# Attention probabilities divided on GpSimd ahead of the transposes, and a maximum taken in two parts

**Profiler page.** The page is one execution under the profiler, slowest core; times in us unless marked ns, Lnnn a source line. Parts: engine busy times, 40 slices in busy tenths (PEclk is TensorE's granted clock), DMA queues, the critical chain, the costliest instruction groups (busy, mean ns, idle before and its releaser), DMA issues.

```text
span 2991.6 us, 57456 instructions
## 1 busy us (share of the span) xinstructions
PE 2854.0 (95%) x24887; PEld 2452.8 (82%) x24887; DVE 1162.6 (39%) x1811; ACT 1038.8 (35%) x1779; POOL 1046.0 (35%) x721
## 2 busy tenths in 40 slices
PE   6998999988999999999999999899999999999999
PEld 5888888866788888899999878788787788878887
DVE  3854442345711123422222377444235722242223
ACT  4543222245622223422222265332226532333223
POOL 3335543302133332322222223455420344434443
PEclk8999999999999999999999999999999999999999
DMA  7224332200022232222222131322210034323332
GB/s 256 62 62 147 116 100 73 60 19 9 4 64 64 78 99 57 64 64 64 65 63 64 57 99 43 115 88 83 86 46 4 23 96 134 109 81 96 99 99 78
DMA packets 306027, 230.89 MB, mean 77 GB/s; under 512 B 25265, under 2 KB 277617, under 8 KB 304881
## 3 DMA queue, kind: packets, MB, share of 16 engines
q1 hardware_dynamic: 299152, 202.48, 22.7%
q0 software_dynamic: 3776, 17.91, 1.7%
q10 hardware_dynamic: 2848, 6.82, 0.6%
HBM read 216.17 MB, written 11.98 MB: 76 GB/s over the span
## 4 chain that ended last, share of the span: by engine, by line
PE 89%; DVE 4%; issue 2%; ACT 2%; DMA 1%; SPq 1%; POOL 1%; ACTq 0%; DVEq 0%; POOLq 0%
PE ps L484 20%; PE ps L486 20%; PE ps L485 20%; PE ps L642 6%; PE ps L596 3%; PE ps L617 2%; PE ps L634 2%; PE ps L523 1%; PE ps L972 1%; PE ps L500 1%; PE ps L950 1%; DVE stat L1813 1%; PE ps L502 1%; PE ps L922 1%; PE ps L501 1%
## 5 line engine op out<-in xcount | busy, mean ns | idle before, releaser
L2259 POOL TENSOR_TENSOR wl<-wring,wh 128x1024 fp32r<-128x1024 f32 (+1 forms) x310 | 720.6, 2326 | 1339.3 <-ACT wh L1338 1334.8
L484 PE MATMUL ps<-hh,wh 128*128 128x496 f32 (+2 forms) x2168 | 769.3, 355 | 6.9 <-DVE R L2106 3.5
L486 PE MATMUL ps<-hh,wl 128*128 128x496 f32 (+2 forms) x2168 | 758.9, 350 | 0.0
L485 PE MATMUL ps<-hl,wh 128*128 128x496 f32 (+2 forms) x2168 | 758.6, 350 | 0.0
L484 PEld LDWEIGHTS ps<-hh,wh 128*128 128x128 f32 x2168 | 408.7, 189 | 65.2 <-issue 6.3
L1338 ACT ACTIVATE wh<-wring 128x1024 fp32r<-128x1024 f32 (+1 forms) x310 | 305.8, 987 | 447.7 <-PE ps L486 424.4
L485 PEld LDWEIGHTS ps<-hl,wh 128*128 128x128 f32 x2168 | 409.1, 189 | 52.8 <-issue 3.4
L486 PEld LDWEIGHTS ps<-hh,wl 128*128 128x128 f32 x2168 | 408.5, 188 | 49.9
L484 PE MATMUL ps<-fh,wh 128*128 128x496 f32 (+2 forms) x744 | 262.8, 353 | 0.0
L486 PE MATMUL ps<-fh,wl 128*128 128x496 f32 (+2 forms) x744 | 262.8, 353 | 0.0
L485 PE MATMUL ps<-fl,wh 128*128 128x496 f32 (+2 forms) x744 | 262.8, 353 | 0.0
(11 more groups left out here) (321 smaller groups left out, 4347.2 us busy)
## 6 DMA issues: line engine op xcount, KB each, us to landing
wring<-in_w_ffn SPq DMA_DIRECT2D x128, 512.0 KB, 3.5
wring<-in_w_in SPq DMA_DIRECT2D x110, 512.0 KB, 3.6
wboth<-in_w_mod SPq DMA_DIRECT2D x80, 512.0 KB, 6.6
wring<-in_w_branch SPq DMA_DIRECT2D x32, 256.0 KB, 2.6
wring<-in_w_out SPq DMA_DIRECT2D x16, 512.0 KB, 4.0
x_store<-R POOLq DMA_DIRECT2D x2, 3072.0 KB, 9.0
R<-x_store POOLq DMA_DIRECT2D x2, 3072.0 KB, 11.0
wring<-in_w_in SPq DMA_DIRECT2D x16, 256.0 KB, 3.7
```

Of the source, the lines that this page charges most:

```text
L484: mm(ps[:, t0:t1], ahk, rh[:, k, t0:t1], start=(k == 0), stop=False)
L485: mm(ps[:, t0:t1], ahk, rl[:, k, t0:t1], start=False, stop=False)
L486: last = mm(ps[:, t0:t1], alk, rh[:, k, t0:t1], start=False, stop=(k == kn - 1))
L2259: G.tensor_tensor(slot_view(wl, n % NSPL, l, name, i), w, slot_view(wh, n % NSPL, l, name, i).bitcast(F32), ALU.subtract)\
```

**Timings so far.**

| what | value |
| --- | --- |
| median of three runs | 2988.04 us (2988.01 to 2989.48) |
| the profiled execution's own time | 2993.4 us |
| its span | 2991.6 us |
| busy, TensorE / VectorE / ScalarE / GpSimd | 95% / 39% / 35% / 35% |
| attention of layer 0 and of layer 1, about | 627 to 820 us and 2243 to 2380 us |
| inverse-sum products (L622) in one item, layer 1 | 0.39 us |
| maximum (L1813) of 768, 512, 256 columns, mean | 953, 692, 418 ns |
| exponential (L1137) of 768, 512, 256 columns, mean | 896, 691, 470 ns |
| reading its sum, mean | 199 ns |
| reciprocal of two sums (L1818), output product (L1827), mean | 155, 285 ns |
| evacuation by VectorE (L1834), 512 columns, mean | 685 ns |
| copy of the inverse sums by ScalarE (L1149), mean | 273 ns |

**Computes.**

```python
def gqa_attend(q, k, v):                      # A
    s = jnp.einsum('bqhgd,bkhd->bhgqk', q, k).astype(F32) * (q.shape[-1] ** -0.5)
    p = jax.nn.softmax(s, axis=-1).astype(v.dtype)
    o = jnp.einsum('bhgqk,bkhd->bqhgd', p, v)
...
        # B, a block of 128 queries
        s_loc = jnp.einsum('bqhd,bqkhd->bhqk', qi, kg).astype(F32) * scale + rpb_flat[:, bi].astype(F32)[None]
        s_ctx = jnp.einsum('bqhd,bchd->bhqc', qi, kc).astype(F32) * scale
        p = jax.nn.softmax(jnp.concatenate([s_loc, s_ctx], axis=-1), axis=-1).astype(v.dtype)
        return (jnp.einsum('bhqk,bqkhd->bqhd', p[..., :nk], vg)
                + jnp.einsum('bhqc,bchd->bqhd', p[..., nk:], vc))
```

**Modification.** The broadcast inverse sums and their copy go. VectorE takes the two reciprocals of item p in turn p, each after its exponential; GpSimd then multiplies each probability tile by its inverse sum in place, and the transposes wait for that; the output is a plain copy. In A latent items the maximum is taken over the 512 latent columns, then over the 256 context columns, and the two are combined.

```diff
--- before.py
+++ after.py
@@ -223,7 +223,6 @@
         gsig = r(S0 + 6144, 2, TOK)
         prow = sb("prow", [P, P])
         mrow = sb("mrow", [P, P])
-        orec = mrow
         tiles = ([4, 5, 0, 1, 2, 3], [5, 4, 3, 2, 1, 0])
         masks = {k: cst[:, C_TRI + HALF * n:C_TRI + HALF * n + HALF] for n, k in enumerate(("UI", "LI", "US", "LS"))}
         ident_half = cst[:, C_IDH:C_IDH + HALF]
@@ -590,6 +589,8 @@
                             w0 = (0, 64, 192, 256)[t]
                             runs = ((0, (w0, w0 + 256)), (256, ctx))
                         for c0, (n0, n1) in runs:
+                            if c0 and br == "A":
+                                last.then_inc(*pe_done.mark("S latents", l, p))
                             for u in range(2):
                                 lo = HD * u
                                 q, k = (qk[:, hp, :], qk[:, 4, :]) if br == "A" else (qB[:, hp, :], kB[:, hp, :])
@@ -614,20 +615,15 @@
                         for b in range(nk):
                             for u in range(2):
                                 c0 = HD * (u if br == "A" else 2 * hp + u)
-                                mm(PS[3][HD * u:HD * u + HD, 512:512 + P], vt[b][:, c0:c0 + HD],
-                                   probT[br][:, u, b, :], start=(b == 0), stop=(b == nk - 1))
-                        pe.wait_ge(*dve_done.at("rsum", l, p - 2))
-                        for u in range(2):
-                            inv = stat[:, 2 * ((p - 2) % 4) + u, 1:2]
-                            last = mm(PS[3][HD * u:HD * u + HD, 512 + P:512 + 2 * P], inv.to_broadcast([P, HD]), ident,
-                                      start=True, stop=True)
+                                last = mm(PS[3][HD * u:HD * u + HD, 512:512 + P], vt[b][:, c0:c0 + HD],
+                                          probT[br][:, u, b, :], start=(b == 0), stop=(b == nk - 1))
                         last.then_inc(*pe_done.mark("O", l, p - 2))
                     if 1 <= p <= len(work):
 
                         br, hp, t = work[p - 1]
                         nk = key_tiles(br, t)
                         for u in range(2):
-                            pe.wait_ge(*act_done.at("exp", l, p - 1, u))
+                            pe.wait_ge(*pool_done.at("prob", l, p - 1, u))
                             for b in range(nk):
                                 to = PS[2][:, 512 * u + P * b:512 * u + P * b + P] if b < 4 else \
                                     PS[3][:, 256 * u + P * (b - 4):256 * u + P * (b - 4) + P]
@@ -1144,10 +1140,6 @@
                     exps(p, 0)
                     if not late:
                         exps(p, 1)
-                if p >= 2:
-                    eng.wait_ge(*pe_done.at("O", l, p - 2))
-                    nc.scalar.activation(orec[:, :], PS[3][:, 512 + P:512 + 2 * P], ACT.Copy)\
-                        .then_inc(*act_done.mark("rsums", l, p - 2))
                 if 1 <= p <= len(work):
                     br, hp, t = work[p - 1]
                     nk = key_tiles(br, t)
@@ -1800,7 +1792,8 @@
                     if p < len(work):
                         br, hp, t = work[p]
                         n = key_tiles(br, t) * P
-                        dve.wait_ge(*pe_done.at("S", l, p))
+                        split = br == "A" and t < LT
+                        dve.wait_ge(*pe_done.at("S latents" if split else "S", l, p))
                         for u in range(2):
                             ps, sl = score_ps(l, p)[u], 2 * (p % 4) + u
                             if br == "B" and t < LT:
@@ -1810,21 +1803,33 @@
                                 V.tensor_tensor(ps[:, 0:256], ps[:, 0:256], ebias[:, h % 4, (1, 0, 0, 2)[t], :], ALU.add)\
                                     .then_inc(*dve_done.mark("bias", l, p, u))
                                 dve.wait_ge(*dve_done.at("bias", l, p, u))
+                            if split:
+
+                                if u:
+                                    dve.wait_ge(*dve_done.at("max", l, p, 0))
+                                V.tensor_reduce(stat[:, sl, 0:1], ps[:, 0:LAT], AX.X, ALU.max, negate=True)
+                                dve.wait_ge(*pe_done.at("S", l, p))
+                                V.tensor_reduce(small[:, 57:58], ps[:, LAT:TOK], AX.X, ALU.max, negate=True)\
+                                    .then_inc(*dve_done.mark("max parts", l, p, u))
+                                dve.wait_ge(*dve_done.at("max parts", l, p, u))
+                                V.tensor_tensor(stat[:, sl, 0:1], stat[:, sl, 0:1], small[:, 57:58], ALU.min)\
+                                    .then_inc(*dve_done.mark("max", l, p, u))
+                                continue
                             V.tensor_reduce(stat[:, sl, 0:1], ps[:, 0:n], AX.X, ALU.max, negate=True)\
                                 .then_inc(*dve_done.mark("max", l, p, u))
-                    if 1 <= p <= len(work):
-                        sums = stat[:, 2 * ((p - 1) % 4):2 * ((p - 1) % 4) + 2, 1:2]
-                        dve.wait_ge(*act_done.at("exp", l, p - 1, 1))
-                        V.reciprocal(sums, sums).then_inc(*dve_done.mark("rsum", l, p - 1))
+                        for u in range(2):
+                            total = stat[:, 2 * (p % 4) + u, 1:2]
+                            dve.wait_ge(*act_done.at("exp", l, p, u))
+                            V.reciprocal(total, total).then_inc(*dve_done.mark("inverse", l, p, u))
                     if p >= 2:
                         br, hp, t = work[p - 2]
-                        dve.wait_ge(*act_done.at("rsums", l, p - 2))
-                        ps, inv = PS[3][:, 512:512 + P], orec[:, :]
+                        dve.wait_ge(*pe_done.at("O", l, p - 2))
+                        ps = PS[3][:, 512:512 + P]
                         o = (oA if br == "A" else oB)[:, hp, t * P:t * P + P]
                         if br == "B" and t < LT:
                             o = by_window(oB[:, hp, 0:LAT])[:, 2 * t:2 * t + 2, :, :]
-                            ps, inv = (v.rearrange("p (g r c) -> p g r c", g=2, r=8) for v in (ps, inv))
-                        V.tensor_tensor(o, ps, inv, ALU.mult).then_inc(*dve_done.mark("o", l, p - 2))
+                            ps = ps.rearrange("p (g r c) -> p g r c", g=2, r=8)
+                        V.tensor_copy(o, ps).then_inc(*dve_done.mark("o", l, p - 2))
                     if 1 <= p <= len(work):
                         br, hp, t = work[p - 1]
                         nb = min(key_tiles(br, t), 4)
@@ -2481,6 +2486,12 @@
                         bias_load(2 * hp + 2 + t)
                     if br == "B" and hp < 3 and t in (2, 3):
                         bias(2 * hp + t)
+                    n = key_tiles(br, t) * P
+                    for u in range(2):
+                        pool.wait_ge(*dve_done.at("inverse", l, p, u))
+                        pr = prob[br][p % 2][:, u, 0:n]
+                        G.tensor_tensor(pr, pr, stat[:, 2 * (p % 4) + u, 1:2].to_broadcast([P, n]), ALU.mult)\
+                            .then_inc(*pool_done.mark("prob", l, p, u))
 
                 for i in range(1, 24):
                     split(l, "gate", i)
```

**Forecast.** VectorE was taken to pace branch B, TensorE to be full in A, its loop hardly shorter. B latent +27, A latent +6, context +6, switch +5, filling and draining +4: +48 us, 3036 us, range 3012 to 3062.

**Outcome.** The kernel now needs 1.1% more time.

The changed kernel takes 3019.72 us (median of five runs, 3017.59 to 3025.20) against 2988.01 us before (five runs): a ratio of 1.0111, 95% interval 1.0098 to 1.0124. It is slower by about 32 us. The page of the changed kernel shows the work moved as the diff says: GpSimd gains 178 us of multiplications, and no engine but it changes its busy time by more than 26 us.

A forecast was written before the change was run, and what follows sets the result against it.

The forecast's parts named there:

- The direction: Whole kernel: slower, at 3036 us, with chance 0.93; faster 0.04, within 0.2% 0.03.
- the main cause: VectorE's order: an item's reciprocal waits in its own turn for the second exponential, ahead of the previous item's evacuation.
- The term for the context items: Attention stages: the 16 context items cost some +6 us.
- one reading of the trace before: Neighbourhood (branch B) latent items before the change: VectorE sets the pace, 3.33 us an item with 0.25 us idle.
- Branch B, forecast 4.2 us an item and +27 us: Neighbourhood latent items: exponential ends at 3.1 us, then 0.15, 0.2, 0.7: 4.2 instead of 3.33; 32 items cost 27.
- GpSimd under the items, off the path: Latent items: GpSimd's added 3.6 us (A) or 2.5 (B) fits under the item, mostly off the path.
- Branch A, forecast +6 us for its latent items: Second exponential starts 0.1 to 0.3 us later, losing TensorE's saving: about +6 us over 32 items.
- The switch from A to B, forecast +5 us: Where branch A ends, its last probabilities queue behind bias loads and masks on GpSimd: +5 us.
- filling and draining, +4: Attention stages: filling and draining add +4 us.
- The way to the other side, 2964 us,: Exponential ready in time everywhere, TensorE keeps the pace, 80 items save 0.3 us each: 2964 us; faster given 0.04.

**Why the prediction was right.**

The prediction was 3036 us with a range of 3012 to 3062; the kernel takes 3019.7, 32 us more than before where 48 were forecast. The direction and the main cause were right, and the forecast increase was half as large again as the measured one. The term for the context items was too large by the most, some 5 us, and one reading of the trace before was wrong.

**The main cause.** VectorE works its queue off in order. The change puts the reciprocal of an item's second sum into the item's own turn, so in branch B VectorE stands idle 0.92 us an item for ScalarE's exponential while the finished transposes of the item before wait to be copied out of PSUM; items went from 3.33 to 4.07 us apart. With that one reciprocal moved behind the evacuation, in branch B alone, the changed kernel took 2993.6 us instead of 3019.7. With the early reciprocal alone put into the kernel before, that kernel took 3025.0 us instead of 2986.2. The Trainium skill says the same of the queue, on the page "PSUM — Partial Sum Buffer", section "Engine vs sequencer instructions": ScalarE's, VectorE's and GpSimdE's queues are strict FIFO. The trace agrees: transposes that ended at 2372.59 us were copied out from 2373.76 on, behind the reciprocal that started at 2373.49.

**Branch B, forecast 4.2 us an item and +27 us.** The step held. Measured were 4.07 us, and +22.9 us over nearly all of B, 3 of them in context items. The forecast added 0.15, 0.2 and 0.7 us end to end behind the exponential, for the reciprocal, the copy of the output and the evacuation; in the trace the three start 0.08 to 0.19 us after each other and the next bias addition starts 0.60 us after the evacuation does, so they overlap. The forecast's reason for the old pace was wrong: it said that VectorE set it. In 39.96 us of branch B before the change TensorE was busy for 39.96 and VectorE for 36.14, and VectorE waited 0.25 us an item for TensorE's scores. The sum took the measured 3.33 us and so did not suffer.

**GpSimd under the items, off the path.** It held, but for the switch between the branches. GpSimd's work was forecast at 3.6 us for an A latent item (768 keys) and 2.5 for a B one (512 keys); it took 2.9 and 2.1. With the multiplication left out and VectorE's order kept, the kernel took 3015.7 us, 4 us less than the changed kernel, and B items stayed 4.07 us apart. With the late reciprocal in branch B, GpSimd shows: 16 weight loads then waited 5.9 us for it in 39 us of branch B, and TensorE's matmuls 1.9 us.

**Branch A, forecast +6 us for its latent items.** The mechanism held: the second exponential was to start 0.1 to 0.3 us later, and it does by 0.19. The first maximum starts 0.43 us sooner after the scores, but the parts, their waits and the combining take 2.50 us for two heads (2306.03 to 2308.53) where two whole reductions took 1.88, and TensorE's saved products turn into idle time. With the maximum in one part again the items took 4.53 us instead of 4.72, and the kernel 3011.6 us instead of 3019.7; undoing this half of the change alone gives back 8 us. That the measured +5.1 us of branch A lies near the forecast is luck in part: the latent items' own lengthening is about 3.6 of it, items in which TensorE's clock fell add about 3.3, which the forecast had not, and the context items give back 1.8.

**The switch from A to B, forecast +5 us.** Measured +6.2 us, of which 5.4 in layer 1. There the last A probabilities queue on GpSimd behind the bias loads and masks: with the multiplication gone the stretch took 16.0 us instead of 20.25 (14.9 before).

**Context items, forecast +6 us, and filling and draining, +4.** These were the steps that were mis-sized. Context items of branch A became shorter, 3.95 and 2.95 us to the next scores instead of 4.18 and 3.17, some 1.8 us less in all; the kernel before with the early reciprocal, which keeps the inverse-sum products and their copy, kept 4.18 and 3.17. Only the context items of branch B grew, by the 3 us counted above, so they measured about +1 us together. Draining cost 1.8 us.

**The way to the other side, 2964 us,** wanted the exponential to be ready in time everywhere. It was not: TensorE's 0.3 us an item came back as waits in both branches (0.24 us an item in A, 0.89 in B). Even with the wait out of branch B the kernel stayed at 1.0028 of before.

**What to carry to other kernels.**

Where an engine's queue serves several items at once, an instruction that needs the newest result belongs behind the work that is ready for the older ones: its place costs what it waits, not what it lasts (a 0.16 us reciprocal was worth 26 us here). Before taking products off an engine that is busy all the time, look for the next loop behind it: here scores, maxima and exponentials took 4.53 us where TensorE had taken 4.63, so 0.3 us less on TensorE could give 0.1 at most. Splitting a reduction to start it earlier pays only if what the parts and their waits add is less than the head start, counted for the last of the reductions that the next engine needs: here they added 0.62 us to a head start of 0.43.

**What the runs showed of the hardware.**

GpSimd multiplies 128x768 values by a broadcast column in 1467 ns and 128x256 in 614, a slope of (1467 - 614) / 512 = 1.67 ns a column. The bias additions, whose second operand is a mask repeated over eight rows, had a slope of 2.1 ns (587 ns for 192 columns, 721 for 256), and the forecast had taken that one. The Trainium skill, "GPSIMD Engine Reference", section 3.1, gives about 2.6 cycles an element for a two-input operation; by that, at the 1.2 GHz of the same section, 768 columns would be an estimated 1.66 us, and the trace's 1.47 lies below it.

TensorE's granted clock fell inside branch A of layer 0. Busy time of each engine in two stretches of the changed kernel, the second line one item later (us, PE, PEld, DVE, ACT, POOL busy, then the granted clock, DMA share, GB/s):

```profile
684.00:688.00 4.00, 3.99 (x19) 2.14 (x19) 2.37 (x7) 0.66 (x2) 1.97 (x2) 0.57 0.02 4
...
689.87:694.59 4.72, 4.48 (x44) 3.27 (x45) 3.38 (x11) 2.96 (x7) 2.89 (x3) 1.00 0.00 0
```

At a mean of 0.57, so at the 1.2 GHz level for most of the stretch, the scores took 2.87 us instead of 1.56 and the item 5.87 instead of 4.72. TensorE had stood idle 1.99 us right before. All four groups of items in branch A of layer 0 had such an item in the changed kernel (5.93, 5.93, 5.87 and 5.49 us); before, only the first had (5.62). In the place of the third, TensorE had been idle 1.57 us before the change and its clock stayed at 1.00. In layer 1 the first item alone had such a fall, in both kernels (5.90 and 5.93 us). What tips it was not tried.
